# Experts in four column groups, with plain fp32 weights and lists of 32 tokens

### What is the reference?

```python
N_EXPERTS, EXPERT_TOPK, EXPERT_FF = 32, 2, 256     # D = 1024, T = 256

def hierarchical_moe(h, w_rg, b_rg, w_re, b_re, w_g, w_u, w_d):
    ...
    g_logits = (hf @ w_rg + b_rg).astype(jnp.float32)
    g_sel = jnp.argmax(g_logits, axis=-1).astype(jnp.int32)
    p_group = jnp.take_along_axis(jax.nn.softmax(g_logits, axis=-1), g_sel[:, None], axis=1)
    e_logits = (jnp.einsum('td,gde->tge', hf, w_re) + b_re).astype(jnp.float32)
    e_in = jnp.take_along_axis(e_logits, g_sel[:, None, None], axis=1)[:, 0]
    top_vals, top_idx = lax.top_k(e_in, EXPERT_TOPK)
    weight = p_group * jax.nn.softmax(top_vals, axis=-1)
    expert_id = g_sel[:, None] * EXPERTS_PER_GROUP + top_idx.astype(jnp.int32)
    ...
    def expert_block(args):
        xb, e = args
        return (jax.nn.silu(xb @ w_g[e]) * (xb @ w_u[e])) @ w_d[e]
    ...
    out = jnp.zeros((T, D), h.dtype).at[slot_tok].add(ys * slot_w[:, None])
```

### What does the change do?

Each expert gets a list of its own, of 32 slots. Four experts are computed at once: their lists stand as four weight tiles of 128x32 in four column groups of TensorE, and each group streams the weights of its own expert, in plain fp32, into its own 32 partitions of PSUM. There are twelve buffers for expert weights (four for each of gate, up and down) that lie over raw, split and other buffers which are free by then; the loads of round q+1 of a kind wait until the products of round q of that kind are done (one semaphore for four experts). The gather of the lists is in four pieces of 256 slots, and the pieces after the first follow the first gate and up products. The scatter adds up all eight rounds in PSUM, and the residual is added once at the end. The router finds the top two over all 32 experts, with the other groups masked, before the lists are made. If an expert has more than 32 tokens, a second pass computes all 32 experts on all tokens, for the tokens that found no slot.

```diff
+NQ = NE // 4
+SLOTS = 32
...
+        h_slots = nc.alloc_sbuf_tensor_at("h_slots", [P, 4, KT, T], F32, offset=offset_of["h_both"])
+        pick = sb_over("pick", "hidhi0", 0, [P, 2, NE * SLOTS])
...
+        expert_w = [[ar(6144, UW), ada_raw[:, 0, :], ada_raw[:, 1, :], raw[2][:, :]],
+                    [raw[0][:, :], raw[1][:, :], plain_over("whi2"), plain_over("wlo2")],
+                    [plain_over(name) for name in ("whi0", "wlo0", "whi1", "wlo1")]]
...
# loads
+            sp.wait_ge(sem("mixed"), 1)
+            expert_load(GATE, 0, 0)
             sp.wait_ge(sem("mixed"), 2)
...
+            expert_load(GATE, 1, 1)
+            expert_load(GATE, 2, 2)
+            sp.wait_ge(split[2], n_loads[2])
+            expert_load(GATE, 3, 3)
+            sp.wait_ge(split[0], n_loads[0])
+            expert_load(UP, 0, 0)
...
+            sp.wait_ge(used[1], n_loads[1])
+            expert_load(DOWN, 2, 2)
+            expert_load(DOWN, 3, 3)
+            for q in range(1, NQ):
+                for kind in (GATE, UP, DOWN):
+                    sp.wait_ge(expert_used[kind], q)
+                    for j in range(4):
+                        expert_load(kind, j, 4 * q + j)
...
# TensorE
+            def into_hidden(q, kind):
+                for j in range(4):
+                    pe.wait_ge(expert_landed[kind][j], 16 * (q + 1))
+                if q:
+                    pe.wait_ge(sem("moe_silu") if kind == GATE else sem("moe_hidT"), q)
+                h = h_slots[:, q // 2, :, (q % 2) * P:(q % 2 + 1) * P]
+                for k in range(KT):
+                    for j in range(4):
+                        sl = slice(SLOTS * j, SLOTS * (j + 1))
+                        mm = pe.matmul(ps[sl, kind, 0:CH], h[:, k, sl], expert_w[kind][j][:, k * CH:(k + 1) * CH],
+                                       start=(k == 0), stop=(k == KT - 1))
+                mm.then_inc(expert_used[kind], 1)
...
+            def out_of_hidden(q):
+                for j in range(4):
+                    pe.wait_ge(expert_landed[DOWN][j], 16 * (q + 1))
+                pe.wait_ge(sem("moe_hidT"), q + 1)
+                if q:
+                    pe.wait_ge(sem("y_split"), 2 * q)
+                for n in range(2):
+                    for k in range(2):
+                        for j in range(4):
+                            sl = slice(SLOTS * j, SLOTS * (j + 1))
+                            mm = pe.matmul(ps[sl, 6 + n, :], hidT[:, k, sl], expert_w[DOWN][j][:, k * D + n * 512:k * D + (n + 1) * 512],
+                                           start=(k == 0), stop=(k == 1))
...
+            gather(0, slice(0, T))
...
+            into_hidden(0, GATE)
...
+            into_hidden(0, UP)
+            for r in range(1, 4):
+                gather(r, slice(r * T, (r + 1) * T))
...
+            for q in range(NQ):
+                if q:
+                    into_hidden(q, GATE)
+                    into_hidden(q, UP)
+                hidden_turn(q)
...
+                if q == NQ - 1:
+                    zeros_into(ps[:, GATE, 0:T], 30)
+                out_of_hidden(q)
...
+                scatter(q)
...
# VectorE
+            first_best(masked, best1, cand, hot1, c_("rank_all"), NE)
+            link(stt(rest, hot1, BIG, masked, ALU.mult, ALU.add))
+            first_best(rest, best2, cand, hot2, c_("rank_all"), NE)
...
+            picks(0, 8)
+            picks(8, NE)
+            gathered_low(0, 0)
+            link(dve.tensor_scalar(crowded, ps[:, 1, 2 * NE:3 * NE], float(SLOTS), None, ALU.is_gt))
```

More of the change, by code:

```diff
@@ L21 @@
 NE = 32
+NQ = NE // 4
+SLOTS = 32
+UNPICKED = 1024.0
+MASKED_OUT = -1.0e30
 NG = 4
@@ L146, in build @@
     const_np, const_at = constants()
-    late_at = const_at["iota"][0]
+    late_at = const_at["before"][0]
     ctx = ExitStack()
@@ L288, in build @@
         used = [sem(f"used{s}") for s in range(3)]
-        landed_odd = [sem(f"landed_odd{s}") for s in range(3)]
+        expert_landed = [[sem(f"{kind}_landed{j}") for j in range(4)] for kind in ("gate", "up", "down")]
+        expert_used = [sem(f"{kind}_used") for kind in ("gate", "up", "down")]
         ada_landed = [sem(f"ada_landed{i}") for i in range(2)]
@@ L301, in __call__ @@
                 self.eng.wait_ge(sem(name), self.n[name])
[L303 to L323, removed]
         weighed = {"ffn0": 0, "ffn1": 5, "ffn2": 10}
-        b_moe = first["moe"]
+        n_loads = [len(w) for w in widths]
         block = ctx.enter_context(nc.Block())
@@ L508, in _, with expert_load @@
                 load_unit("blk2", u)
[L511 to L526, removed]
+            def expert_load(kind, j, e):
+                w = (a["w_exp_gate_2"], a["w_exp_up_2"], a["w_exp_down_2"])[kind]
+                w = w[0, e] if isinstance(e, int) else w[0, bass.ds(e, 1)].rearrange("e k n -> (e k) n")
+                w = w.rearrange("(p k) n -> p k n", p=P)
+                sp.dma_start(expert_w[kind][j].rearrange("p (k n) -> p k n", k=w.shape[1]), w).then_inc(expert_landed[kind][j], 16)
+            sp.wait_ge(sem("mixed"), 1)
+            expert_load(GATE, 0, 0)
             sp.wait_ge(sem("mixed"), 2)
@@ L529, in _ @@
             small(g_rows[:, :], a["final_norm_2"].rearrange("(o d) -> o d", o=1).to_broadcast([P, D]), "g_landed")
[L530 to L533, removed]
-            sp.wait_ge(sem("overflow_known"), 1)
[L535 to L540, removed]
+            expert_load(GATE, 1, 1)
[4 more added lines that the diff above has]
+            expert_load(UP, 0, 0)
+            sp.wait_ge(split[1], n_loads[1])
+            expert_load(UP, 1, 1)
+            sp.wait_ge(used[2], n_loads[2])
+            expert_load(UP, 2, 2)
+            expert_load(UP, 3, 3)
+            sp.wait_ge(used[0], n_loads[0])
+            expert_load(DOWN, 0, 0)
+            expert_load(DOWN, 1, 1)
+            sp.wait_ge(used[1], n_loads[1])
[6 more added lines that the diff above has]
+                        expert_load(kind, j, 4 * q + j)
+            sp.wait_ge(sem("overflow_known"), 1)
+            has_spill = sp.value_load(overflow[0:1, 0:1], min_val=0, max_val=1)
+            with sp.If(has_spill > 0):
+                with sp.Fori(0, NE) as e:
+                    for kind in (GATE, UP, DOWN):
+                        sp.wait_ge(expert_used[kind], e + NQ)
+                        expert_load(kind, 0, e)
             for t in range(2):
@@ L720, in keep_clock, with zeros_into @@
                     pe.matmul(ps[:, 5, T:2 * T], zeros[:, :], zeros[:, :].rearrange("p (o n) -> p o n", o=1).to_broadcast([P, 2, P]),
+                              start=True, stop=True, skip_group_check=True)
+            def zeros_into(o, n):
+                for _ in range(n):
+                    pe.matmul(o, zeros[:, :], zeros[:, :].rearrange("p (o n) -> p o n", o=1).to_broadcast([P, 2, P]),
                               start=True, stop=True, skip_group_check=True)
@@ L1209, in _ @@
             turn_pair(3).then_inc(sem("logits_ready"), 1)
-            wait("router_max")
+            wait("router_sel")
             wait("late_landed", 16)
[L1213 to L1216, removed]
@@ L1217, in _ @@
-            pe.matmul(ps[:, 1, 2 * NG:3 * NG], ones, hot[:, 0, :], start=True, stop=False)
-            pe.matmul(ps[:, 1, 2 * NG:3 * NG], ones, hot[:, 1, :], start=False, stop=True).then_inc(sem("ranked"), 1)
+            pe.matmul(ps[:, 1, 0:NE], c_("before"), sel[:, 0, :], start=True, stop=True)
+            pe.matmul(ps[:, 1, NE:2 * NE], ones, sel[:, 0, :], start=True, stop=False)
+            pe.matmul(ps[:, 1, NE:2 * NE], c_("before"), sel[:, 1, :], start=False, stop=True)
+            pe.matmul(ps[:, 1, 2 * NE:3 * NE], ones, sel[:, 0, :], start=True, stop=False)
@@ L1220, in dealt, with gather @@
+            pe.matmul(ps[:, 1, 2 * NE:3 * NE], ones, sel[:, 1, :], start=False, stop=True).then_inc(sem("ranked"), 1)
             def dealt(t, k, n):
                 return t.rearrange("p (q k) -> p k q", k=n)[:, k, :]
+            def gather(r, columns_):
+                for i in range(4):
+                    if r:
+                        pe.wait_ge(sem(("gathered_act", "gathered_dve")[i % 2]), 2 * (r - 1) + i // 2 + 1)
+                    elif i >= 2:
+                        wait("x_kept")
+                    for k in (2 * i, 2 * i + 1):
+                        n = 0
+                        for t in range(2):
+                            for part in (htok_hi, htok_lo):
+                                mm = pe.matmul(ps[:, 2 + i, (k % 2) * T:(k % 2 + 1) * T], dealt(part[:, t, :], k, KT),
+                                               pick[:, t, columns_], start=(n == 0), stop=(n == 3))
+                                n += 1
+                    mm.then_inc(sem("gathered"), 1)
@@ new lines, in hidden_turn @@
+            def hidden_turn(q):
+                pe.wait_ge(sem("moe_hidden"), q + 1)
+                for k in range(2):
```

(243 more changed lines are left out.)

285 lines of the change are left out of this document (64 added, 221 removed).

### Where does the old version spend its time?

One profiled execution on the slowest core, in us unless ns is written; L12 is line 12 of the kernel. 1 busy time (PEld: TensorE's weight loads), 2 busy tenths in 40 slices (PEclk: granted clock), 3 DMA queues, 4 the chain that ended last, 5 costly groups with the idle time before them and its releaser, 6 DMA issues.

```text
span 1654.6 us, 28566 instructions
## 1 busy us (share of the span) xinstructions
PE 1569.7 (95%) x11921; PEld 1459.2 (88%) x11921; DVE 1144.6 (69%) x1194; ACT 807.5 (49%) x872; POOL 17.2 (1%) x24
## 2 busy tenths in 40 slices
PE   5999999789999999999999999999899979999997
PEld 2899998579999899999998999998788969999996
DVE  2877877658778787866656555556554678988896
ACT  2544444435444454445335444453355367767775
POOL 0000000300000000000000000000000000000000
PEclk8999999799999999999999999999899989999999
DMA  9997767437878677764644555553433537888984
GB/s 335 304 330 275 268 239 273 146 100 256 305 279 288 244 279 281 284 224 133 200 152 154 178 183 183 167 162 109 128 103 102 195 130 302 346 349 349 357 343 165
DMA packets 203342, 380.45 MB, mean 230 GB/s; under 512 B 12661, under 2 KB 157946, under 8 KB 190970
## 3 DMA queue, kind: packets, MB, share of 16 engines
q1 hardware_dynamic: 203258, 379.25, 65.0%
HBM read 378.18 MB, written 1.05 MB: 229 GB/s over the span
## 4 chain that ended last, share of the span: by engine, by line
PE 82%; DVE 8%; ACT 4%; DMA 4%; issue 2%; SPq 0%; DVEq 0%; ACTq 0%
PE ps L605 16%; PE ps L607 15%; PE ps L606 15%; PE ps L633 10%; PE ps L634 5%; PE ps L1253 3%; PE ps L1255 3%; PE ps L1254 3%; DVE wlo L1792 2%; ACT whi L1363 2%; PE ps L1279 1%; PE ps L1280 1%; PE ps L1281 1%; DMA ada_raw<-in_w_ada_dram 1%; DVE wlo L2349 1%
## 5 line engine op out<-in xcount | busy, mean ns | idle before, releaser
L1792 DVE TENSOR_TENSOR wlo<-raw,whi 128x2048 fp32r<-128x2048 f32 (+1 forms) x191 | 432.9, 2266 | 268.7 <-ACT whi L1363 268.5
L1363 ACT ACTIVATE whi<-raw 128x2048 fp32r<-128x2048 f32 (+1 forms) x191 | 360.4, 1887 | 186.5 <-PE ps L607 156.9
L605 PE MATMUL ps<-h_both,whi 128*128 128x256 f32 x1320 | 381.9, 289 | 1.2 <-DVE wlo L1792 0.9
L607 PE MATMUL ps<-h_both,wlo 128*128 128x256 f32 x1320 | 374.5, 284 | 0.0
L606 PE MATMUL ps<-h_both,whi 128*128 128x256 f32 x1320 | 374.5, 284 | 0.0
L605 PEld LDWEIGHTS ps<-h_both,whi 128*128 128x128 f32 x1320 | 252.1, 191 | 9.9 <-issue 4.9
L633 PE MATMUL ps<-h_both,whi 128*128 128x512 f32 x704 | 253.9, 403 | 2.5 <-DVE h_both L1802 2.5
L606 PEld LDWEIGHTS ps<-h_both,whi 128*128 128x128 f32 x1320 | 252.3, 191 | 1.8 <-issue 1.4
L607 PEld LDWEIGHTS ps<-h_both,wlo 128*128 128x128 f32 x1320 | 252.3, 191 | 0.0
L605 PE MATMUL ps<-hidhi,whi 128*128 128x256 f32 x704 | 201.1, 286 | 2.8 <-DVE wlo L1929 2.8
L607 PE MATMUL ps<-hidhi,wlo 128*128 128x256 f32 x704 | 199.3, 283 | 0.0
(11 more groups left out here) (301 smaller groups left out, 2702.0 us busy)
## 6 DMA issues: line engine op xcount, KB each, us to landing
ada_raw<-in_w_ada_dram SPq DMA_DIRECT2D x72, 1024.0 KB, 5.3
raw<-in_ffn_wg_dram SPq DMA_DIRECT2D x44, 1024.0 KB, 6.9
raw<-in_ffn_wu_dram SPq DMA_DIRECT2D x44, 1024.0 KB, 5.4
raw<-in_ffn_wd_dram SPq DMA_DIRECT2D x44, 1024.0 KB, 5.9
raw<-in_w_in_dram SPq DMA_DIRECT2D x18, 1024.0 KB, 5.2
raw<-in_w_exp_down_dram SPq DMA_DIRECT2D x16, 1024.0 KB, 4.9
raw<-in_w_exp_gate_dram SPq DMA_DIRECT2D x16, 1024.0 KB, 6.8
raw<-in_w_exp_up_dram SPq DMA_DIRECT2D x16, 1024.0 KB, 8.8
```

The lines of the kernel that those rows point to most:

```text
L605: pe.matmul(o, wh, xh, start=start, stop=False, skip_group_check=shared)
L607: return pe.matmul(o, wl, xh, start=False, stop=stop, skip_group_check=shared)
L1363: act.activation(whi[s][:, 0:width], raw[s][:, 0:width], ACT.Copy).then_inc(high[s], 1)
L1792: dve.tensor_tensor(wlo[s][:, 0:width], raw[s][:, 0:width], whi[s][:, 0:width].bitcast(F32), ALU.subtract).then_inc(split[s], 1)
```

### How long did it take before?

| what | before |
|---|---|
| median of three runs | 1655.69 us (1654.95 to 1656.14) |
| profiled execution, its own time | 1656.37 us |
| span of the profile | 1654.6 us |
| TensorE busy, of the span | 1569.7 us (95%) |
| VectorE busy, of the span | 1144.6 us (69%) |
| ScalarE busy, of the span | 807.5 us (49%) |
| HBM read | 378.18 MB, 229 GB/s over the span |
| loads of expert weights | 96 of 1024 KB |
| chain that ended last | TensorE 82%, VectorE 8%, ScalarE 4%, DMA 4% |

### What happened to the run time?

The kernel now needs 3.4% less time.

The kernel takes 1598.56 us (median of four runs, 1596.16 to 1604.58) against 1655.91 us before (also the median of four); the ratio is 0.9661, with a 95% interval from 0.9641 to 0.9682.

The account below looks back on a forecast made before the run. The expert stage, TensorE-bound before, was to be bound by weight loads: resuming near 1349 us, 225 us of loads until 1574, about 4 + 12 us of tail to 1590, with gaps 1597 us; range 1574 to 1626.

Parts of the forecast that it names:

- The four column groups overlap almost wholly: Expert products: four groups overlap, so gate, up and down take 3.2 us each, some 10 us for four experts.
- The estimate for a kernel with no overlap at all: Expert stage, slower case: without overlap of the groups, products of 300 us and work beside them end near 1690 us.
- Loads resume near 1349 us: Start of expert stage: loads stop after twelve, until first gate products free their slots, and resume near 1349 us.
- The wider top two: Router, ahead of the first list: the wider top two adds about 3 us.
- The 84 loads left take 225 us at 392 GB/s: Expert weights after the first twelve loads: 88.1 MB take 225 us at 392 GB/s, until 1574 us.
- Some gaps in the loads, 7 us: Expert loads: some gaps move the end from 1590 to 1597 us.
- A tail of 16 us: After the last load: last down products, scatter and final norm take about 4 + 12 us, giving 1590 us.
- The clock may fall to half in the waits: TensorE in the expert stage: at half clock, four experts' products take 20 us instead of some 10.
- More than 32 tokens for one expert, some 1900 us: Strongest way to slower: all 32 experts loaded and computed again, at least 257 us of loads, ending near 1900 us.

### Why was the prediction right, and where its terms were not?

**Main cause.** In the expert stage the kernel before was bound by TensorE and its three split products, and the kernel after is bound by the loads of expert weights. For four experts TensorE was busy without a pause for 35 us before; after the change it is busy for some 18 us of the 30 us that their 12.6 MB of loads take, and idle for the rest. Two runs show both halves of this. With half of the bytes taken from the expert loads of the kernel before, it took 1652.5 us against 1654.4 us (within the spread of its runs); with half taken from the later expert loads of the kernel after, it took 1510.0 us against 1598.6 us. The change has several parts at once (lists of 32 slots, plain fp32 weights, column groups, twelve buffers); only the overlap of the groups was taken away by itself, so what each of the others gives is open.

**The forecast.** It was 1597 us, from 1574 to 1626, and 1598.56 us was measured. The mechanism was right: products off the path, loads at full share, a start that waits for the first gate products. What it left out is a second stop of the loads, behind the later pieces of the gather. Three terms of its sum were mis-sized: against what was set down the loads took 13 us less, the gaps 10 us more and the tail 2 us more. That they nearly cancel, so that the sum came within 2 us, is luck.

- *The four column groups overlap almost wholly; 3.2 us for gate, up or down of four experts.* Right in kind: 3.59 us for up and 3.67 us for down at full clock. That the size is so close is in part luck, as a row was misread. In the kernel before, 32 matmuls of this form last 391 ns each and take 2.6 us together; the forecast took from this 0.4 us for a set of four products, eight sets for gate. But a plain fp32 product leaves two matmul records, so these 32 are 16 products, in four sets of 0.64 us that stand alone. In the kernel after, eight sets in a row take 3.59 us, 0.45 us each. With the gate and up products of each expert in a row, gate and up together took 21.92 us in place of 7.09, a factor of 3.1, and the kernel 1630.8 us. The estimate for a kernel with no overlap at all, 1690 us, stays untried, as the down products still overlapped in that run. The Trainium skill, "TensorE: Matmul & The Clock Gate", Part 3, gives 2.38x for three column tiles of 32 with 512 columns; the four of this case, with fp32 and 256 columns, agree with the direction and give 3.1.
- *Loads resume near 1349 us.* Right in time, as the first gate products ended at 1347.3 us and the loads were under way at 1348, but errors of its parts cancel in it. Gather and first gate were 14.4 us instead of 10. Against that, the stage in front ended 3.9 us earlier than before the change, which the forecast did not count; part of this may be chance, as in the run with each expert's products in a row, whose stage in front is the same, it ended 2.8 us later than here. The wider top two cost less than the 3 us set down for it: from the last squares of the norm to the first picks it was 9.6 us before and 10.4 us after.
- *The 84 loads left take 225 us at 392 GB/s.* The rate was mis-sized. It had been worked out as the rate over the busy share, from windows in which the loads kept stopping for buffers, and the busy share of such a window also counts time in which little is moved: in the kernel before, the stretch from 1413 to 1417 us moved 430 GB/s at a share of 1.02, the one from 1409 to 1413 us 244 GB/s at 0.73, which would make 334 at full share. The window of 378 GB/s at a share of 1.01, from 1316 us, held 3 us with smaller packets at 283 GB/s, and then 422 and 429. At a steady share of 1.01 the rows of the kernel after show 419 to 421 GB/s, by which 88.1 MB take 209 us and four experts 30 us instead of 32. The Trainium skill, "DMA: Bandwidth & Descriptors", section Bandwidth, gives 425 GB/s for a 16 MB transfer, issued from GpSimd, to a single core with its neighbour idle; these rows, of 1 MB loads issued from SyncE, come within 2% of it.
- *Some gaps in the loads, 7 us.* Mis-sized: there is one gap, of 17 us (1369.5 to 1386.5 us, at 13 GB/s). The forecast counted the gather once, as the first piece, and left out that the other three pieces (23.4 us of TensorE) stand between the first up and the first down products. Until the first down is done, its four slots hold back every load behind them in the queue, which waits 28.6 us there. With the first down moved ahead of those pieces, and the second gate and up after the first of them, the kernel took 1582.0 us, 16.5 us less.
- *A tail of 16 us.* It was 18.3 us, from the last load at about 1576.5 us to the end of the span at 1594.8: the last down products stand behind 30 products with zeros, 3.59 us.
- *The clock may fall to half in the waits.* In part: the mean granted clock of the later windows is 0.72 to 0.89, between its two levels of 1.2 GHz (0.5) and 2.4 GHz. It cost nothing there, since the DMA share stayed at 1.00 to 1.01; when the loads were halved the clock was 1.00 in the rounds.
- *More than 32 tokens for one expert, some 1900 us.* It did not happen: HBM reads were 378.14 MB, as before the change.

As a sum: 1348 us, 21.5 us for the first 8 of the 84 loads, 17 us of gap, 190 us for the other 76, and 18.3 us of tail make 1594.8 us, the span.

### What carries over to other kernels?

A DMA share of 0.9 does not mean that loads are the bound: halving the bytes shows it in one run, and here nearly the same cut was worth 2 us before the change and 89 us after it. Once a change hands the bound to the loads, look for whatever holds a slot at the start of the stage; work that only later rounds need, put ahead of the first use of a slot, can stop the loads for most of its length (here 17 us, for 23.4 us of gather). For a rate at full load, read a window in which the queue never waits for a buffer; a rate divided by the busy share came out 7% too low here.

### What did the runs show of the hardware?

The gather got much longer. It fills twice as many slots, 1024 in place of 512, and with 256 columns behind each weight load in place of 512 it needs four times as many loads. Its weight loads on TensorE in the kernel after (L1255), and beside them those of the products that deal out the slots' weights (L1323), with the least, median and longest duration in ns:

```profile
L1255 PEld LDWEIGHTS ps<-pick,htok_hi x64: 312/338/343, 1332.9 to 1377.1; 128*128 128x128 f32 x64
...
L1323 PEld LDWEIGHTS ps<-arena,pick x32: 186/192/192, 1347.2 to 1350.7; 128*128 128x128 f32 x32
```

A weight tile of 128x128 whose columns stand eight elements apart took 338 ns to load; one with its columns side by side took 192 ns, as did those of the fp32r weights in the layers before it. The gather reads its tokens with that step. Its last 96 products of 256 columns took 23.38 us, 244 ns each at a clock of 1.00, where other fp32r products of 256 columns followed each other every 120 ns. Before the change, 32 such loads (333 ns) served 512 columns each; now 128 serve 256 each, and the gather went from some 10 us to 31 us (7.99 + 23.38).

The clock did not set this pace. The gather alone, in the windows of its first piece and of the later three (us, length, TensorE busy, weight loads busy, clock, DMA share, GB/s):

```profile
1332.00:1340.90 8.90, 7.96 (x32) 7.79 (x32) 0.61 0.00 0
1354.50:1378.00 23.50, 23.42 (x96) 23.22 (x96) 1.00 0.65 273
```

The first 32 products, at a mean clock of 0.61, took 250 ns each, and the later 96, at 1.00, took 244 ns. From 1335 to 1337 us the granted clock was 0.50, the lower of its two levels (1.2 GHz), and the products still started every 240 ns. The experts' weight loads of 32 columns, in contrast, took 110 ns at full clock (from 1387 us) and 178 ns at a mean clock of 0.57 (from 1418.7 us). Two kinds of fp32 transposes point the same way as the step: a weight tile with its columns side by side (the lists being turned) took 141 ns, one with columns two elements apart (the hidden values being turned) took 201 ns. That the step is the reason is still only argued from these rows; no run changed it alone.

Every plain fp32 product stands in the trace as two matmul records: the 32 products of one gate are 64 records. The Trainium skill, "FP8 and Floating Point Precision", TensorE Precision Notes, counts four passes for a true fp32 product; what the trace shows is two records, each of 379 ns at full clock for 256 columns, where an fp32r product is one record of 283 ns. How many passes stand in a record no run shows.
